# Odd expert weight chunks on GpSimd's DMA queue, token scatters behind chunk 11

**Trace summary.** One profiled execution on the slowest core, in us unless ns is written; L12 is line 12 of the kernel. 1 busy time (PEld: TensorE's weight loads), 2 busy tenths in 40 slices (PEclk: granted clock), 3 DMA queues, 4 the chain that ended last, 5 costly groups with the idle time before them and its releaser, 6 DMA issues.

```text
span 1431.4 us, 25191 instructions
## 1 busy us (share of the span) xinstructions
PE 1342.9 (94%) x10439; PEld 825.6 (58%) x10498; DVE 948.9 (66%) x1544; ACT 691.2 (48%) x1042; POOL 130.8 (9%) x112
## 2 busy tenths in 40 slices
PE   5999899999999999999999899989999999999992
PEld 2356445444444444444357444459988988978971
DVE  6875897465531254215966786367788888888886
ACT  4335776234220233103355764157576576676672
POOL 0010410320000000030010100500400000000003
PEclk9999999999999999999999999999999999999996
DMA  5530585315320334003430100128899899999975
GB/s 196 195 97 30 189 293 187 133 60 203 134 89 0 132 132 161 0 0 123 152 104 16 30 1 1 60 113 332 336 357 368 316 345 371 352 334 371 342 279 192
DMA packets 39849, 255.08 MB, mean 178 GB/s; under 512 B 5610, under 2 KB 6634, under 8 KB 25274
## 3 DMA queue, kind: packets, MB, share of 16 engines
q1 hardware_dynamic: 30202, 219.62, 41.5%
q0 software_dynamic: 8960, 33.26, 7.0%
q10 hardware_dynamic: 576, 0.64, 0.1%
HBM read 217.76 MB, written 33.65 MB: 176 GB/s over the span
## 4 chain that ended last, share of the span: by engine, by line
PE 74%; DVE 15%; ACT 7%; issue 2%; DMA 1%; ACTq 0%; POOL 0%; DVEq 0%
PE bank L1079 19%; PE bank L1080 18%; PE bank L1081 17%; DVE arena L894 6%; ACT arena L756 4%; PE bank L1282 3%; PE bank L1328 2%; PE bank L1298 2%; DVE bank L1970 2%; DVE arena L1993 1%; PE bank L403 1%; PE bank L1189 1%; PE bank L1126 1%; PE bank L1188 1%; PE bank L1176 1%
## 5 line engine op out<-in xcount | busy, mean ns | idle before, releaser
L894 DVE SCALAR_TENSOR_TENSOR arena<-arena 128x3072 f16<-128x3072 f32 x86 | 288.8, 3358 | 57.5 <-ACT arena L756 55.1
L756 ACT ACTIVATE arena<-arena 128x3072 f16<-128x3072 f32 x86 | 237.0, 2756 | 0.1
L1079 PE MATMUL bank<-arena 128*128 128x144 bf16 (+3 forms) x880 | 214.1, 262 | 9.1 <-DVE arena L894 4.2
L1080 PE MATMUL bank<-arena 128*128 128x144 f16 (+3 forms) x880 | 213.9, 262 | 0.0
L1081 PE MATMUL bank<-arena 128*128 128x144 bf16 (+3 forms) x870 | 210.1, 261 | 0.0
L1080 PE MATMUL bank<-hl,wring_hi 128*128 128x512 f16 x352 | 133.4, 379 | 2.1 <-DVE hl L1692 1.0
L1080 PE MATMUL bank<-hl,arena 128*128 128x512 f16 x352 | 133.4, 379 | 1.2 <-DVE hl L1692 1.1
L1079 PE MATMUL bank<-hh,arena 128*128 128x512 bf16 x350 | 132.7, 379 | 1.1
L1079 PE MATMUL bank<-hh,wring_hi 128*128 128x512 bf16 (+1 forms) x338 | 128.3, 380 | 0.6
L1081 PE MATMUL bank<-hh,wring_lo 128*128 128x512 bf16 x339 | 128.5, 379 | 0.0
L1081 PE MATMUL bank<-hh,arena 128*128 128x512 bf16 x332 | 125.8, 379 | 0.0
(11 more groups left out here) (313 smaller groups left out, 2655.5 us busy)
## 6 DMA issues: line engine op xcount, KB each, us to landing
arena<-in_ew SPq DMA_DIRECT2D x86, 1536.0 KB, 9.1
arena<-in_dw SPq DMA_DIRECT2D x22, 1536.0 KB, 6.6
wstage<-in_w_chunk SPq DMA_DIRECT2D x44, 512.0 KB, 3.6
expert_results<-iota POOLq DMA_DIRECT2D x9, 2048.0 KB
arena<-in_cmp_w SPq DMA_DIRECT2D x2, 2048.0 KB, 9.4
expert_slots<-iota POOLq DMA_DIRECT2D x5, 512.0 KB
xT<-expert_slots SPq DMA_DIRECT2D x5, 512.0 KB, 11.0
expert_results<-wstage SPq DMA_DIRECT2D x5, 512.0 KB
```

The lines of the kernel that those rows point to most:

```text
L756: act.activation(ew_hi_[:, G % EP, :], ew[:, G % ES, :], ACT.Copy, scale=SW).then_inc(M["hi_ready"], 1)
L894: dve.scalar_tensor_tensor(out=ew_lo_[:, G % EP, :], in0=ew[:, G % ES, :], scalar=SW, in1=ew_hi_[:, G % EP, :], op0=ALU.mult, op1=ALU.subt ...
L1079: pe.matmul(out, w_hi, x_hi, start=first, stop=False)
L1080: pe.matmul(out, w_hi, x_lo, start=False, stop=False)
```

**Starting point.**

| | before |
|---|---|
| time, median of 3 runs | 1432.78 us (1432.44 to 1433.69) |
| profiled execution: time, span | 1433.19 us, 1431.4 us |
| TensorE busy | 1342.9 us (94% of the span) |
| VectorE / ScalarE / GpSimd busy | 948.9 / 691.2 / 130.8 us |
| from 1030 to 1080 us: TensorE busy, DMA share | 49.07 of 50 us, 0.91 |
| DMA queue of SyncE (hardware_dynamic) | 219.62 MB |
| DMA queue of GpSimd (software_dynamic) | 33.26 MB |

**Reference program.**

```python
def moe_ffn(x, router_w, wg, wu, wd):
    logits = (x @ router_w).astype(jnp.float32)
    top_val, top_idx = lax.top_k(logits, TOP_K)
    w = jax.nn.softmax(top_val, axis=-1)
    gate = jnp.sum(jax.nn.one_hot(top_idx, N_EXPERTS, dtype=jnp.float32) * w[..., None], axis=-2).astype(x.dtype)
    y = jnp.zeros_like(x)
    for e in range(N_EXPERTS):
        y = y + gate[..., e:e + 1] * swiglu(x, wg[e], wu[e], wd[e])
    return y
```

**Patch.** Chunk 0 stays on SyncE's queue in three parts. Chunk 1, which was loaded there in two parts, is now one transfer, and all odd chunks are issued by GpSimd with the same wait for the slot. GpSimd's eight scatters, which stood alone in its program, now come after its load of chunk 11.

```diff
         def first_part(p):
             if p < 3:
-                return 0, slice(p * DM, (p + 1) * DM), ew_first[p]
-            return (1, slice(0, DM), ew_loaded[1]) if p == 3 else (1, slice(DM, 3 * DM), ew_loaded[0])
+                return 0, slice(p * DM, (p + 1) * DM), ew_first[p] if p < 2 else ew_loaded[0]
+            return 1, slice(0, DM) if p == 3 else slice(DM, 3 * DM), ew_loaded[1]
...
+        def load_chunk(engine, expert, G):
+            if G >= ES:
+                engine.wait_ge(M["lo_ready"], FC + max(G - ES, 1) + 1)
+            engine.dma_start(ew[:, G % ES, :], chunk_of(expert, G % FC)).then_inc(ew_loaded[G % ES], 16)
+
+        def experts_pool(pool, scatter):
+            pool.wait_ge(*ready("order"))
+            for G in range(NG):
+                n, f = divmod(G, FC)
+                if f == 0:
+                    expert = pool.value_load(order[0:1, n:n + 1], min_val=0, max_val=NE - 1)
+                if G % 2 == 1:
+                    load_chunk(pool, expert, G)
+                if G == FC:
+                    scatter()
...
         def experts_sp(sp):
...
-                if G >= ES:
-
-                    sp.wait_ge(M["lo_ready"], FC + max(G - ES, 1) + 1)
-                if G < 2:
-                    for p in ((0, 1, 2), (3, 4))[G]:
+                if G >= 2 and G % 2 == 0:
+                    load_chunk(sp, expert, G)
+                elif G == 0:
+                    for p in range(3):
                         _, part, loaded_ = first_part(p)
                         sp.dma_start(ew[:, G, part], chunk_of(expert, G)[:, part]).then_inc(loaded_, 16)
-                else:
-                    sp.dma_start(ew[:, G % ES, :], chunk_of(expert, f)).then_inc(ew_loaded[G % ES], 16)
                 if f == 1 and n >= 2:
                     store(n - 2)
                 if f == 3 and n + 1 >= 2 and n + 1 < NE:
                     load_rows(n + 1)
...
-            pool.wait_ge(*ready("rows"))
-            pool.wait_ge(*ready("blank"))
-            for i in range(TT):
-                ...
+            def scatter():
+                pool.wait_ge(*ready("rows"))
+                pool.wait_ge(*ready("blank"))
+                for i in range(TT):
+                    pool.wait_ge(*ready("tok_h", i))
+                    pool.wait_ge(*ready("tok_l", i))
+                    for at in (0, TT):
+                        pool.indirect_dma_start(slots_dram, bass.IndirectOffsetOnAxis(
+                            ap=row_index[:, at + i:at + i + 1], axis=0), tok_[:, i, :], None
+                            ).then_inc(*signal("blank", "slotted", by=16))
+
+            experts_pool(pool, scatter)
```

More of the change, by code:

```diff
@@ L378, in trunk @@
         ew_loaded = [sem(f"moe_w_loaded{i}") for i in range(ES)]
-        ew_first = [sem(f"moe_first_loaded{i}") for i in range(3)]
+        ew_first = [sem(f"moe_first_loaded{i}") for i in range(2)]
         def x_ready(l, stage):
@@ L977, in experts_dve, with chunk_of @@
                                 remainder_again(f + LEAD)
+        def chunk_of(expert, f):
+            return io["ew"][bass.ds(expert * FC + f, 1)].rearrange("a p n -> p (a n)")
+        def load_chunk(engine, expert, G):
[12 more added lines that the diff above has]
+                    scatter()
         def experts_sp(sp):
@@ L997, in load_rows @@
                                  slots_dram[a:a + w, :]).then_inc(*signal(f"wstage{n % WS}", "slots", n, by=16))
-            def chunk_of(expert, f):
-                return io["ew"][bass.ds(expert * FC + f, 1)].rearrange("a p n -> p (a n)")
             sp.wait_ge(*ready("order"))
```

**Effect.** Run time went up by 0.65%.

The changed kernel takes 1442.4 us (1441.23 to 1444.62) against 1432.61 us (1431.31 to 1433.69) for the kernel before, medians of four runs each: a ratio of 1.0065, 95% interval 1.0045 to 1.0085. It is 9.8 us slower. The profiled execution of after is the fastest of its four; against that of before it is 8.0 us slower, and what follows explains those.

The account below looks back on a forecast made before the run. TensorE was taken to bound the expert stage, so stalls are not made up: 1432.8 + 6 (odd chunks) + 6 (chunk 13) + 2 (start) gives about 1447 us, range 1434 to 1475.

Parts of the forecast that it names:

- TensorE bounds the stage and no load is waited for, so there is nothing to gain: Expert stage: TensorE-bound, ScalarE's conversions idle only 0.1 us in 86 instances, so quicker loading has almost nothing to remove.
- A load has some 13 us from the freeing of its slot until it is wanted, and needs 9.1: Whole-chunk loads: some 13 us available, landing 9.1 us, at most 13.1; leaves 4 us in the middle case, nothing in the worst.
- Scatters delay chunk 13: 6 us: GpSimd's queue: chunk 13 issued near 1030 instead of 1021.8, lands near 1045, wanted at about 1038.9; stall of 6 us.
- Chunks 1 and 3 compete with chunk 0: 2 us: Start of the expert stage: chunks 1 and 3 now compete with chunk 0, costing 2 us.
- GpSimd prepares odd loads slowly beside VectorE's remainder: Odd chunks start 1 to 4 us later and share engines with the even ones; 6 us of stalls over 43 odd chunks.
- The strongest way to a faster kernel: Two queues move more, SyncE's 10 us scatter wait spares odd chunks, chunks 2 and 3 come earlier: 1428 us; faster 0.06.

**Why the prediction was right in its direction, and where its terms were off.**

The change makes the kernel 9.8 us slower (1442.4 against 1432.6 us), and the loads of three chunks out of 88 are the cause. Chunk 13 was held up because GpSimd issues it behind eight token scatters in its program: free to go at 1024.44 us, issued at 1033.09, landed after 13 us, a stall of 4.33 us for ScalarE. With chunks 1 and 3 on the second queue, ScalarE waited 3.21 us for the last third of chunk 0, which landed after 10.5 us instead of 5.2, and 1.16 us for chunk 2. With chunk 13 alone put back on SyncE's queue the kernel took 1437.15 us, with chunks 1 and 3 alone put back 1438.7 us, with all three put back 1432.96 us, within 0.2% of the kernel before, although 41 chunks stayed with GpSimd.

- *TensorE bounds the stage and no load is waited for, so there is nothing to gain.* Right. From chunk 15 to chunk 87 the changed kernel runs 8.45 to 8.46 us behind the old one in every chunk: in that execution, the fastest of its four, the second queue gained or lost no more than 0.01 us over 345 us. In the three kernels with chunks put back, small waits for loads, at chunks 16 to 26 and once at chunk 45, added 1.5 to 2.5 us to the profiled execution, so it is not free in every timing; with all three chunks put back the whole kernel was 0.1% slower than before, at most 0.19%. The DMA engines moved 425 GB/s at the start of the stage, 427 before.
- *A load has some 13 us from the freeing of its slot until it is wanted, and needs 9.1.* Right in the middle case: in the trace of before the time between the two is 13.05 us in the median, 11.7 at the least, and the loads of the new queue land after 9.4 us in the median, which is why most of them are in time. (The period of 4.8 us that it was worked out from does not fit the 4.98 us beside it, which would give 13.8.) Chunk 13 had more: 17.3 us in the changed kernel. The late issue took 8.65 of them and left 8.7, less than the 13 us that the load then needed.
- *Scatters delay chunk 13: 6 us.* The mechanism was right; the chunk was put at 1045 us and ScalarE took it at 1046.11. The wait was 4.3 us rather than 6. The late start does not explain this, as it moved both ends: the chunk was issued at 1033.1 us where 1030 was forecast, and wanted at 1041.8 where 1038.9 was. What was smaller is the landing, 13 us and not the 15 between the forecast's 1030 and 1045. But the stall also cost clock: TensorE idled for 4.27 us, its granted clock averaged 0.64 from 1052 to 1056 us, and 1.7 us went there. From chunk 12 to chunk 15 the loss is 8.46 - 2.82 = 5.6 us. That the sum came close to the 6 is luck in part: one part was forecast too large, and the clock was not named at all.
- *Chunks 1 and 3 compete with chunk 0: 2 us.* Right in kind and somewhat too small: 2.6 us from the first load of the stage to chunk 12, and no more than 0.2 us with those two put back. By the medians, putting them back gave 3.7 us.
- *GpSimd prepares odd loads slowly beside VectorE's remainder (the pass over a chunk that computes its low float16 part), 6 us over 43 chunks.* This step failed: it is the main reason why the forecast of 1447 us was 4.6 us too high. A plain load kept GpSimd for 0.54 us, at most 0.64, in all 44 cases, and none was waited for after chunk 13. Most start when a remainder has just ended, so few could be slowed; but those that could were not. The load begun at 976.56 lay wholly beside a remainder (976.55 to 979.91) and took 0.54 us:

```profile
976.56 0.54 POOL L986 DMA_DIRECT2D arena<-in_ew  x1 [19.58 <-DVEq L918]
976.55 3.36 DVE L894 SCALAR_TENSOR_TENSOR arena<-arena 128x3072 f16<-128x3072 f32 x1 [0.70 <-ACT arena L756]
```

  With chunks 1, 3 and 13 put back, two more loads lay in or almost in a remainder, at 973.14 and 1064.16 us, and took 0.64 and 0.54 us. The 3.3 us were read off scatters, and a scatter is not a plain load: the scatters of the changed kernel again took 3.27 to 3.71 us beside a remainder and 0.96 us elsewhere. The Trainium skill ("SBUF — State Buffer", section "Who interferes with whom") says that a VectorE instruction with two inputs in SBUF contends with a GpSimd instruction that reads SBUF, and not with one that only writes it. The scatters, whose row numbers and data lie in SBUF, agree, and so do the loads, which only write there.
- *The strongest way to a faster kernel was that SyncE's wait for the scatters frees odd chunks.* That wait (9.6 us before, 10.9 after) does hold up chunk 15 when all is on SyncE: with the scatters alone made late, chunk 15 was waited for by 2.05 us. But before the change it was covered, so freeing it gave nothing.

Left open: of the terms, 0 + 5.6 + 2.6 = 8.2 us stand in the profiled execution; the other 1.6 us of the measured 9.8 belong to executions of which there is no trace. At chunk 13, neither the late issue nor the slow landing would have cost much alone (estimates from the figures above: issued on time, 13 us of landing fit into 17.3; issued 8.65 us late, the 10.0 us that the same chunk needed on SyncE's queue would have left a stall of 1.3 us). Why it took 13 us behind the scatters in GpSimd's queue is not shown; putting the chunk on SyncE's queue removes both. Chunks 1 and 3 were only put back together. The small waits in the kernels with chunks put back were not traced to a cause; all but one fall at chunks whose load had only 11.7 to 12.9 us in the kernel before, the other (chunk 26) had 14.1.

**What to carry to other kernels.**

An engine issues its transfers in the order of its program: before loads go to an engine that has other transfers to issue, find the load that comes right behind them and compare its delay with its slack; here one such load carried 5.6 of the 8.5 us lost in the profiled execution, and 41 others together cost some 0.1%. Where the first transfers of a stage are each waited for, as here, a second queue divides the same engines among them and delays the one wanted first. Where the consumer never waits for loads, a second queue has nothing to give. And before a duration is carried over from one kind of transfer to another, look for one of the second kind in the same place: the scatter was slowed beside VectorE's work, the plain load was not.

**What the runs showed of the hardware.**

- After an idle stretch of 4.27 us of TensorE the granted clock fell to 0.64 on average over the next 4 us, and the stall of 4.3 us cost 5.6 us. The same happened with chunks 1 and 3 put back (idle for 4.3 us at the same place, 0.79 over 8 us, 1.6 us lost).
- The granted clock can differ between executions where nothing was changed for it: from 950 to 960 us, ahead of the first chunk, it averaged 0.83 in three of the six profiled executions and 1.00 in the three others, and the first conversion came 5.3 to 5.5 us after the first load in the former and 4.0 in the latter. A loss counted from such a point can be off by 1.3 us.
- Beside VectorE's remainders GpSimd's indirect scatters took 3.3 to 3.9 us instead of some 1.0, its plain loads 0.54 to 0.64 us as elsewhere.
- GpSimd takes 0.54 us to issue a load of 1536 KB, SyncE 0.33 us, and the medians to landing are 9.4 and 8.9 us.
- Full DMA engines alone did not make a load late: with a share of 0.94 to 1.02 from 1020 to 1035 us, chunk 13 on SyncE's queue landed 10.0 us after its issue (10.5 in the kernel before), 7 us before ScalarE took it.
